# Two reorderings in a fused decoder step: page and value-row loads in attention, sample outputs in the recurrent mixer

## The chip, the cores and the metric

The kernel runs on one core of a Trainium2 chip. The metric is the device time of one execution, in microseconds (us), as the median of several executions. The engines are TensorE (PE in the profile; PEld is its weight load), VectorE (DVE), ScalarE (ACT), GpSimd (POOL) and SyncE (SP), which here only issues DMAs; "SPq" in a row is SP's queue of instructions.

## The reference

One step of a two-layer decoder for a prompt of 1024 tokens and for 8 sample sequences of 4 tokens, which share the weights. Layer 0 mixes with a recurrent state (HGRN2), layer 1 with stick-breaking attention. For the samples, attention also reads 1024 earlier positions of keys and values, gathered from a pool of pages through a page table.

```python
def hgrn2_chunk_step(S, xs):
    ...
    att = jnp.einsum('bthk,bshk,btshk->bhts', q, k, dec)
    intra = jnp.einsum('bhts,bshv->bthv', att, v)
    inter = jnp.einsum('bthk,bhkv->bthv', q * jnp.exp(G), S)
    ...
    return S_new, intra + inter

def sb_block(q, k, v, bias, q_pos, k_pos):
    z = jnp.einsum('bqhd,bkhd->bhqk', q, k) / math.sqrt(SB_HEAD_DIM) + bias
    log_1mb = jnp.where(mask, jax.nn.log_sigmoid(-z), 0.0)
    tail = lax.cumsum(log_1mb, axis=3, reverse=True) - log_1mb
    a = jnp.exp(jnp.where(mask, jax.nn.log_sigmoid(z) + tail, -jnp.inf))
    return jnp.einsum('bhqk,bkhd->bqhd', a, v)

    past_k = cache_k[page_table].reshape(db, n_pages * PAGE_SIZE, SB_HEADS, SB_HEAD_DIM)
    past_v = cache_v[page_table].reshape(db, n_pages * PAGE_SIZE, SB_HEADS, SB_HEAD_DIM)
```

Each mixer is followed by a SwiGLU block and a gated per-layer input. All products are float32; the kernel splits each operand of the projections into a high and a low part and does three matmuls in their place (L1958, L1962, L1963).

## The kernel before

It is written engine by engine; each engine runs its own list of instructions, and semaphores order them. The order on each engine is that of the code.

**The recurrent mixer** (`mix(hd)` on PE, eight heads, about 58 to 746 us). Units of the next projection (`fill(hd, point)`: one or two groups of 24 matmuls over 352 tokens, about 3.9 us each) stand between the steps of a head. After `state_terms(hd)` (L2103) come `fill(hd, 9)`, then `outputs(hd)`: the prompt's outputs into banks 5 and 6 (L2113, L2116; they wait for DVE's states), the samples' outputs into bank 7 (one matmul over 32 columns, L2121, and eight over 4 columns, L2123), the samples' new states (L2128, L2129, which signal `pe_us`), and then `fill(hd, 10)` and `output_sums(hd)`. ACT copies the three outputs (L998) as `pe_o` counts them; DVE squares them (L1560) when all three are copied and `pe_us` has come. For the last head the fills 8 to 11 are empty.

**Attention** (about 1911 to 2297 us). Heads are taken in eight pairs. A pair has 12 prompt steps, numbered here 0 to 11; steps 4 and 5, 6 and 7, 8 and 9, 10 and 11 are query tiles 4 to 7 in two parts. PE does in slot n the scores of step n (L2398), the transposes of the weights of step n-2 (L2376), the values of step n-3 (`prompt_values`, L2465) and one half of a unit of sample pages (L2428 for keys, L2443 for values). A unit is four pages of 512 KB; there are 32, kept in two buffers, so unit u is loaded when both halves of unit u-2 have been used (`half_used`).

**Rows of a pair.** For pair j+1, SP loads its rows of keys (`kT_out`), queries (`qT_scratch`) and values (`vT_out`), 512 KB each, by `load_rows` (L608) into the two halves of `raw`. POOL splits keys and queries (L845, L847; `kq_split` counts), then makes differences of the value rows (`value_steps`, L866, L867; `dv_done`). Only after that does POOL turn to the four output parts of pair j: for each, ACT copies a quarter of bank 5 to `o_pair` (L1308, `o_raw`) and POOL splits it (L881, L883, `o_lo`). There is one `o_pair`, so the copy of part 1 waits until POOL is done with part 0. ACT reaches the copy of part 1 in slot 6. PE's values of query tile 4, in slot 7, wait for that copy.

**SP's order in attention** is that of the loop on L636 to L651: in round j the keys and queries of pair j+1, then its values (behind `kq_split`, since they land where its keys lie), then up to four units of pages, the first of which is unit 4j+2. `load_unit` waits for `half_used` first and then, for each page, reads the page's number from the table (`value_load`, L617) and issues its DMA (L618).

Of the kernel before, what the change touches and what calls it, by code (L numbers as in the profile page):

```python
# [26 lines left out]
ACT = mybir.ActivationFunctionType  # L27
# [5 lines left out]
TP = 1024  # L33
NB, QS = 8, 4
TS = NB * QS
T = TP + TS
# [8 lines left out]
PAIRS = HEADS_B // 2  # L45
HD = 64
NPG = 8
POOLPG = 80
# [28 lines left out]
PAGES = 4  # L77
# [153 lines left out]
def wait(eng, sem, value):  # L231

    if isinstance(value, int) and value <= 0:
        return
    eng.wait_ge(sem, value)


def yoco_step(nc, wstream, xT, pT, state, kT_cache, v_cache, table, lbT, gains, g_on, sb_bias, bias_rows,
              yT, st_prompt, st_sample, kT_out, vT_out):
    with ExitStack() as ctx:  # L240
# [304 lines left out]
        def _(sp):  # L545
# [60 lines left out]
            def load_rows(src, j):  # L606
                n = loads.up()
                sp.dma_start(raw[:, (n - 1) % 2, :], src[j * P:(j + 1) * P, 0:TP]).then_inc(kqv_in[(n - 1) % 2], 16)  # L608

            def load_unit(u):  # L610
                wait(sp, half_used, LANES * (u - 1))
                group, n = divmod(u, 16)
                src = kT_cache if n < 8 else v_cache
                sample, half = (n % 4, 1 - n // 4) if n < 8 else ((n - 8) // 2, n % 2)
                for g in range(PAGES):
                    m = (PAGES * group + sample) * NPG + half * PAGES + g
                    phys = sp.value_load(tbl[0:1, m:m + 1], min_val=0, max_val=POOLPG - 1)  # L617
                    sp.dma_start(pages[:, u % 2, g, :], src[bass.ds(phys, 1), :, :].rearrange("o p c -> (o p) c"))\  # L618
                        .then_inc(page_in[u % 2], 16)

            sp.wait_ge(w_ready, BEFORE - 1)
# [19 lines left out]
            for j in range(PAIRS):  # L641
                if j + 1 < PAIRS:
                    sp.wait_ge(kq_split, 2 * j + 2)
                    load_rows(kT_out, j + 1)
                    sp.wait_ge(dv_done, j + 1)
                    load_rows(qT_scratch, j + 1)
                    sp.wait_ge(kq_split, 2 * j + 3)
                    load_rows(vT_out, j + 1)
                while u < UNITS and u < 4 * j + 6:
                    load_unit(u)  # L650
                    u += 1  # L651

            sp.wait_ge(kq_split, 2 * PAIRS)
            load_slab(0)
# [240 lines left out]
        def _(act):  # L895
# [71 lines left out]
            def mix(hd):  # L967
                last = hd == HEADS_A - 1

                wait(act, s_out, 32 * hd)  # L970
                act.dma_start(S0, state[hd, :, :, :]).then_inc(s0_in, 16)
                act.wait_ge(pe_vt, hd + 1)
                nc.scalar.activation(vtok[:, 0:TILES_A, :], psum[:, 3:5, :].rearrange("p a (c v) -> p (a c) v", c=4),
                                     ACT.Copy)
                nc.scalar.activation(vtok[0:TS, TILES_A, :], bank[7][0:TS, 0:P], ACT.Copy).then_inc(v_tok, 1)
                act.wait_ge(unit_free, X_UNIT[hd, 11])
                nc.scalar.activation(OG[hd % 2], OG[hd % 2], ACT.Silu).then_inc(og_act, 1)
                if not last:
                    queries(hd + 1)

                if hd == 0:
                    act.wait_ge(masks, 1)
                act.wait_ge(pe_lev, LEVELS * hd + LEVELS)
                z = psum[:, 3:5, :].rearrange("p a (c t) -> p (a c) t", c=4)
                nc.scalar.activation(att[0:64, :, 64:128], z[0:64, :, 64:128], ACT.Copy)
                nc.scalar.activation(att[0:32, :, 32:64], z[0:32, :, 32:64], ACT.Copy)
                nc.scalar.activation(att[64:96, :, 96:128], z[64:96, :, 96:128], ACT.Copy).then_inc(att_copied, 1)

                act.wait_ge(pe_kt, hd + 1)
                act.wait_ge(att_done, hd + 1)  # L990
                nc.scalar.activation(kdt[:, 0:TILES_A, :], psum[:, 5:7, :].rearrange("p a (c k) -> p (a c) k", c=4),
                                     ACT.Copy)
                nc.scalar.activation(kdt[0:TS, TILES_A, :], bank[7][0:TS, 0:P], ACT.Copy).then_inc(kd_tok, 1)

                o = Q[hd % 2]
                for n, at in enumerate((slice(0, 512), slice(512, TP), slice(TP, T))):
                    act.wait_ge(pe_o, 3 * hd + n + 1)
                    nc.scalar.activation(o[:, at], bank[5 + n][:, 0:at.stop - at.start], ACT.Copy).then_inc(o_copied, 1)  # L998
                if not last:
                    forget_gate(hd + 1)  # L1000

                act.preload_act_table_set("natural_log_exp_and_others")
                act.wait_ge(pe_osum, hd + 1)
                orst3 = orst.rearrange("p (g t) -> p g t", g=G)
                did(nc.scalar.activation(orst3, psum[:, 5:8, 0:GW], ACT.Ln, bias=c_eps[:, 0:1], scale=1.0 / P))
                nc.scalar.activation(orst, orst, ACT.Exp, scale=-0.5).then_inc(orstd_done, 1)
                act.wait_ge(s_done, TILES_A * (hd + 1))
                act.dma_start(st_prompt[hd, :, :], S[:, 0, :]).then_inc(s_out, 16)
                act.wait_ge(s0_done, hd + 1)
                act.dma_start(st_sample[hd, :, :, :], S0).then_inc(s_out, 16)  # L1010
# [926 lines left out]
        def _(pe):  # L1937
# [98 lines left out]
            def fill(hd, point):  # L2036
                for kind, i in fills(hd)[point]:
                    if kind == "x":
                        x_unit(i % G)
                    elif kind == "c":  # L2040
                        if i % 12 == 0:
                            pe.wait_ge(on_done, hd)
                            at_slab[0] = slab()
                        joint_unit(at_slab[0], i // G % 4, i % G)
                    else:
                        if i == 0:
                            pe.wait_ge(on_done, hd)
                            at_slab[0] = slab()
                        unit_a(at_slab[0], i // G, 0, i % G, False)
# [48 lines left out]
            def state_terms(hd):  # L2098

                pe.wait_ge(att_copied, hd + 1)  # L2100
                pe.wait_ge(kd_tok, hd + 1)
                for c in range(TILES_A):
                    last = mm(bank[3 + c // 4][:, c % 4 * P:(c % 4 + 1) * P], kdt[:, c, :], vtok[:, c, :], start=True,  # L2103
                              stop=True)
                    if c % 4 == 3:
                        last.then_inc(pe_u, 1)

            def outputs(hd):
                q = Q[hd % 2]
                pe.wait_ge(att_done, hd + 1)  # L2110
                for c in range(TILES_A):
                    o = bank[5 + c // 4][:, c % 4 * P:(c % 4 + 1) * P]
                    last = mm(o, vtok[:, c, :], att[:, c, :], start=True, stop=c == 0)  # L2113
                    if c:
                        pe.wait_ge(s_done, TILES_A * hd + c)
                        last = mm(o, S[:, c, :], q[:, c * P:(c + 1) * P], start=False, stop=True)  # L2116
                    if c % 4 == 3:
                        last.then_inc(pe_o, 1)
                pe.wait_ge(s0_in, 16 * (hd + 1))
                o = bank[7]  # L2120
                mm(o[:, 0:TS], vtok[0:TS, TILES_A, :], att_s[0:TS, :], start=True, stop=False)  # L2121
                for b in range(NB):
                    last = mm(o[:, QS * b:QS * b + QS], S0[:, b, :], q[:, TP + QS * b:TP + QS * b + QS], start=False,  # L2123
                              stop=b == NB - 1)
                last.then_inc(pe_o, 1)
                pe.wait_ge(s_done, TILES_A * (hd + 1))
                pe.wait_ge(vb_done, hd + 1)
                mm(bank[3], kdt[0:TS, TILES_A, :], vb[hd % 2][:, 0:4, :], start=True, stop=True)  # L2128
                mm(bank[4], kdt[0:TS, TILES_A, :], vb[hd % 2][:, 4:8, :], start=True, stop=True).then_inc(pe_us, 1)  # L2129
# [7 lines left out]
            def mix(hd):  # L2137
                values_turned(hd)
                for l in range(LOW):
                    low_scores(hd, l)  # L2140
                    fill(hd, l)
                high_scores(hd, 32)
                fill(hd, 6)
                high_scores(hd, 64)
                fill(hd, 7)
                keys_turned(hd)
                fill(hd, 8)
                state_terms(hd)
                fill(hd, 9)
                outputs(hd)  # L2150
                fill(hd, 10)
                output_sums(hd)
                fill(hd, 11)
# [499 lines left out]
```

## Time and profile before

| | us |
|---|---|
| median of 3 executions | 3262.69 (3258.02 to 3269.07) |
| profiled execution, its own time | 3269.23 |
| its span, first to last instruction | 3267.5 |
| PE busy / DVE busy / POOL busy / ACT busy | 3098.6 / 1881.3 / 1577.2 / 700.0 |
| mean granted TensorE clock | 0.97 |

The profile is of one execution. PE is busy for 95% of the span, but a busy PE need not run at full clock: each stretch has its granted clock beside it, 1.00 being 2.4 GHz and 0.50 being 1.2 GHz. Idle time is told with the work that ended it.

### The profile page before, as it was taken

What the parts mean: (1) busy time and instruction counts of PE and PEld (TensorE: products, weight loads), DVE (VectorE), ACT (ScalarE), POOL (GpSimd) and SP (SyncE); (2) the same over time, 40 slices, a digit from 0 to 9 for tenths busy, and PEclk for the clock granted to TensorE, in tenths of its full rate; (3) what the DMA queues carried; (4) which work ended last, traced back from release to release, by engine and by line L of the source; (5) the groups of instructions that cost most, each with busy time, mean ns of one, the idle gap of its engine ahead of it and who ended that gap; (6) DMA issues with size and microseconds to landing.
All of it is one profiled execution on the core that took longest, in us unless ns stands there. A gap on an engine that the chain in (4) does not pass through costs nothing.

```text
span 3267.5 us, 60335 instructions
## 1 busy us (share of the span) xinstructions
PE 3098.6 (95%) x24038; PEld 2914.9 (89%) x24038; DVE 1881.3 (58%) x2725; ACT 700.0 (21%) x1177; POOL 1577.2 (48%) x1376
## 2 busy tenths in 40 slices
PE   7999999988999999999999988999999999999998
PEld 6889888878999999998999965656999999999997
DVE  4664656668755565557431347676176556555675
ACT  3111201114101110114110135565041011001142
POOL 5121212213777777773323344333347787778722
PEclk9999999988999999999999999999999999999999
DMA  3111101101111111111122356565211111111112
GB/s 107 46 41 41 47 33 47 47 28 40 46 39 51 52 51 39 51 51 51 48 85 92 131 198 232 201 221 211 81 40 39 52 45 54 42 51 45 65 39 73
DMA packets 73627, 241.26 MB, mean 74 GB/s; under 512 B 10098, under 2 KB 19314, under 8 KB 73074
## 3 DMA queue, kind: packets, MB, share of 16 engines
q1 hardware_dynamic: 65682, 214.72, 18.5%
q10 hardware_dynamic: 7776, 24.11, 2.0%
q8 instruction: 128, 2.10, 0.3%
q14 instruction: 41, 0.34, 0.0%
HBM read 212.46 MB, written 26.35 MB: 73 GB/s over the span
## 4 chain that ended last, share of the span: by engine, by line
PE 79%; DVE 10%; POOL 4%; DMA 2%; issue 2%; ACT 1%; SPq 1%; POOLq 0%; DVEq 0%; ACTq 0%
PE psum L1958 23%; PE psum L1963 22%; PE psum L1962 22%; DVE xl L1369 2%; PE psum L2465 2%; PE psum L2376 1%; PE psum L2398 1%; DVE h L1360 1%; POOL wl L706 1%; PE psum L2074 1%; DMA raw<-out_kT_out 1%; DMA h<-in_v_cache 1%; PE psum L2428 1%; PE psum L2443 1%; POOL wh L704 1%
## 5 line engine op out<-in xcount | busy, mean ns | idle before, releaser
L1958 PE MATMUL psum<-xh,wh 128*128 128x352 f32 x3392 | 1119.3, 330 | 31.8 <-POOL wl L706 14.2
L1963 PE MATMUL psum<-xh,wl 128*128 128x352 f32 x3392 | 1096.5, 323 | 0.0
L1962 PE MATMUL psum<-xl,wh 128*128 128x352 f32 x3392 | 1096.3, 323 | 0.0
L704 POOL CAST wh<-raw 128x512 fp32r<-128x512 f32 (+1 forms) x340 | 275.1, 809 | 1098.5 <-PE psum L1958 1074.1
L1958 PEld LDWEIGHTS psum<-xh,wh 128*128 128x128 f32 x3392 | 644.0, 190 | 54.1 <-issue 32.3
L1962 PEld LDWEIGHTS psum<-xl,wh 128*128 128x128 f32 x3392 | 645.8, 190 | 2.1
L1963 PEld LDWEIGHTS psum<-xh,wl 128*128 128x128 f32 x3392 | 643.4, 190 | 0.0
L706 POOL TENSOR_TENSOR wl<-raw,wh 128x512 fp32r<-128x512 f32 (+1 forms) x340 | 579.7, 1705 | 27.2
L1958 PE MATMUL psum<-ah,wh 128*128 128x352 f32 x1248 | 420.4, 337 | 45.2 <-DVE h L1360 21.4
L1962 PE MATMUL psum<-al,wh 128*128 128x352 f32 x1248 | 411.2, 330 | 0.0
L1963 PE MATMUL psum<-ah,wl 128*128 128x352 f32 x1248 | 411.2, 329 | 0.0
L1701 DVE TENSOR_TENSOR h<-h,psum 128x352 f32<-128x352 f32 x480 | 247.0, 521 | 186.5 <-PE psum L1963 186.0
L1898 DVE TENSOR_TENSOR_SCAN work<-work 128x512 f32<-128x512 f32 (+4 forms) x204 | 245.9, 1236 | 117.4 <-ACT work L1254 116.5
L1958 PEld LDWEIGHTS psum<-ah,wh 128*128 128x128 f32 x1248 | 241.9, 194 | 61.2 <-DVE h L1360 25.9
L1066 ACT ACTIVATE work<-work 128x352 f32<-128x352 f32 x120 | 60.0, 500 | 973.8 <-DVE work L1674 833.6
L1962 PEld LDWEIGHTS psum<-al,wh 128*128 128x128 f32 x1248 | 242.9, 195 | 0.0
L1963 PEld LDWEIGHTS psum<-ah,wl 128*128 128x128 f32 x1248 | 242.4, 194 | 0.0
L1360 DVE TENSOR_TENSOR h<-h,psum 128x352 f32<-128x352 f32 x192 | 96.5, 517 | 121.9 <-PE psum L1963 121.7
L1407 DVE TENSOR_TENSOR work<-psum,rstd 128x352 f32<-128x352 f32 x96 | 49.5, 522 | 191.1 <-PE psum L1963 143.3
L1958 PE MATMUL psum<-sx,wh 128*128 128x352 f32 x480 | 154.8, 322 | 3.7 <-issue 3.2
L1963 PE MATMUL psum<-sx,wl 128*128 128x352 f32 x480 | 154.9, 323 | 0.0
L1962 PE MATMUL psum<-sx,wh 128*128 128x352 f32 x480 | 154.8, 323 | 0.0
(247 smaller groups left out, 4159.4 us busy)
## 6 DMA issues: line engine op xcount, KB each, us to landing
raw<-in_wstream SPq DMA_DIRECT2D x180, 512.0 KB, 3.2
h<-in_kT_cache SPq DMA_DIRECT2D x64, 512.0 KB, 5.2
h<-in_v_cache SPq DMA_DIRECT2D x64, 512.0 KB, 5.3
work<-in_wstream SPq DMA_DIRECT2D x40, 512.0 KB, 3.6
h<-in_xT SPq DMA_DIRECT2D x3, 1408.0 KB, 11.2
out_kT_out<-work ACTq DMA_DIRECT2D x8, 528.0 KB, 2.7
out_vT_out<-work ACTq DMA_DIRECT2D x8, 528.0 KB, 2.7
qT_scratch<-work ACTq DMA_DIRECT2D x8, 528.0 KB, 2.7
```

The costliest lines, as they stand in the source:

```text
L704: nc.gpsimd.tensor_copy(hi, src).then_inc(split_hi, 1)
L706: nc.gpsimd.tensor_tensor(lo, src, flat(hi), ALU.subtract).then_inc(w_ready, 1)
L1066: nc.scalar.activation(gate_s[:, cols(g)], gate_s[:, cols(g)], ACT.Silu).then_inc(gate_act, 1)
L1360: nc.vector.tensor_tensor(h[:, n, cols(g)], h[:, n, cols(g)], b[:, 0:GW], ALU.add)\
L1369: nc.vector.scalar_tensor_tensor(xl[:, k, cols(g)], h[:, k, cols(g)], gain[:, gi, k:k + 1], flat(xh[:, k, cols(g)]), ALU.mult, ALU.subtract)\
L1407: nc.vector.tensor_tensor(dst[:, cols(g)], bank[(units.n - 1) % G][:, 0:GW], rstd[:, cols(g)], ALU.mult)\
L1701: nc.vector.tensor_tensor(h[:, n, cols(g)], h[:, n, cols(g)], DOWN[u % 5], ALU.add) .then_inc(unit_free, 1)
L1898: nc.vector.tensor_tensor_scan(keep, keep, keep, 1.0 if s.first else before[:, e, :], ALU.mult, ALU.bypass).then_inc(scan_done if s.sample ...
L1958: ins = mm(out, wh[:, slot, ws], mh, start=first, stop=False, skip_group_check=resumed)
L1962: mm(out, wh[:, slot, ws], ml, start=False, stop=False, skip_group_check=resumed)
L1963: return mm(out, wl[:, slot, ws], mh, start=False, stop=last, skip_group_check=resumed)
L2465: last = mm(bank[5][r, at], v8[:, s.pair % 2, v:v + HD], wT[:, o % 2, e, c * P:(c + 1) * P], start=s.first and c == 0, stop=s.last and c = ...
```

## The change

Two independent edits.

On SP, `load_unit` reads its four page numbers first, then waits, then issues its four DMAs. In round j, the first unit of pages (unit 4j+2) is issued ahead of the value rows of pair j+1; it used to follow them. On PE, the samples' outputs become a function of their own, called after `state_terms` and ahead of `fill(hd, 9)`; ACT copies them first.

```diff
             def load_unit(u):
-                wait(sp, half_used, LANES * (u - 1))
                 group, n = divmod(u, 16)
...
+                m = (PAGES * group + sample) * NPG + half * PAGES
+                phys = [sp.value_load(tbl[0:1, m + g:m + g + 1], min_val=0, max_val=POOLPG - 1) for g in range(PAGES)]
+                wait(sp, half_used, LANES * (u - 1))
                 for g in range(PAGES):
-                    m = (PAGES * group + sample) * NPG + half * PAGES + g
-                    phys = sp.value_load(tbl[0:1, m:m + 1], min_val=0, max_val=POOLPG - 1)
-                    sp.dma_start(pages[:, u % 2, g, :], src[bass.ds(phys, 1), :, :].rearrange("o p c -> (o p) c"))\
+                    sp.dma_start(pages[:, u % 2, g, :], src[bass.ds(phys[g], 1), :, :].rearrange("o p c -> (o p) c"))\
                         .then_inc(page_in[u % 2], 16)
...
                     load_rows(qT_scratch, j + 1)
+                if u < UNITS:
+                    load_unit(u)
+                if j + 1 < PAIRS:
                     sp.wait_ge(kq_split, 2 * j + 3)
                     load_rows(vT_out, j + 1)
-                while u < UNITS and u < 4 * j + 6:
-                    load_unit(u)
-                    u += 1
+                for v in range(u + 1, min(u + 4, UNITS)):
+                    load_unit(v)
+                u += 4
...
-                for n, at in enumerate((slice(0, 512), slice(512, TP), slice(TP, T))):
+                for n, (b, at) in enumerate(((7, slice(TP, T)), (5, slice(0, 512)), (6, slice(512, TP)))):
...
                 state_terms(hd)
+                sample_outputs(hd)
                 fill(hd, 9)
                 outputs(hd)
```

`sample_outputs` holds the nine matmuls that stood in `outputs` behind the prompt's, with the same waits.

On SP, round 0 of attention, before: the value rows stand ahead of the page reads, and the wait for used pages at the first read.

```order
L608 DMA raw<-out_kT_out 128x1024 [waits kq_split,stg_out1,stg_out0]
L608 DMA raw<-qT_scratch 128x1024 [waits dv_done]
L608 DMA raw<-out_vT_out 128x1024 [waits kq_split]
L617 TENSOR_LOAD tbl [waits half_used]
L617 ISA x2
L618 ISA
L618 DMA h<-in_kT_cache 128x1024
```

The same place in the changed kernel; between the first and second piece lie three more reads, between the second and third three more page DMAs.

```order
L608 DMA raw<-out_kT_out 128x1024 [waits kq_split,stg_out1,stg_out0]
L608 DMA raw<-qT_scratch 128x1024 [waits dv_done]
L615 TENSOR_LOAD tbl
...
L618 ISA [waits half_used]
L618 DMA h<-in_kT_cache 128x1024
...
L608 DMA raw<-out_vT_out 128x1024 [waits kq_split]
```

The load of the value rows has moved behind a wait for PE and behind four page DMAs; the reads have moved ahead of that wait.

On PE, before, in head 1: the samples' outputs (L2121, L2123) stand between the prompt's outputs and the samples' states.

```order
L2113 MATMUL psum<-work 128x128
L2116 MATMUL psum<-work 128x128
L2121 MATMUL psum<-work 128x32
L2123 MATMUL psum<-work 128x4 x8
L2128 MATMUL psum<-work 128x512
L2129 MATMUL psum<-work 128x512
L1958 MATMUL psum<-xh,wh 128x352
```

After the change they follow the state terms (now L2106), with a projection unit behind them.

```order
L2106 MATMUL psum<-work 128x128 x8
L2117 MATMUL psum<-work 128x32
L2119 MATMUL psum<-work 128x4 x8
L1961 MATMUL psum<-xh,wh 128x352
L1965 MATMUL psum<-xl,wh 128x352
```

The nine matmuls have moved one unit and the prompt's outputs ahead; nothing else on PE has moved.

## Rows read from the trace of the kernel before

**Rows 1.** Waits of PE in attention: us in total, times, longest.

```profile
PE psum L2443 <- DMA h<-in_v_cache: 16.0, 4, 6.0
PE psum L2465 <- ACT vnT L1308: 9.0, 3, 4.9
```

**Rows 2.** Timeline of PE: start, us, instruction, idle before it in brackets.

```profile
1942.35 0.44 PE L2465 MATMUL psum<-work 128*64 128x128 f32 x4
...
1986.38 0.69 PE L2465 MATMUL psum<-work 128*64 128x128 f32 x4 [3.72 <-ACT vnT L1308]
...
2035.10 1.94 PE L2443 MATMUL psum<-h,work 128*32 128x128 f32 x32 [5.42 <-DMA h<-in_v_cache]
...
2130.05 0.44 PE L2465 MATMUL psum<-work 128*64 128x128 f32 x4 [0.43 <-ACT vnT L1308]
```

**Rows 3.** Timeline of PE: second use of units 0, 4, 8 and 16.

```profile
1933.20 1.07 PE L2428 MATMUL psum<-h,qblk 128*32 128x512 f32 x8
...
1973.25 1.06 PE L2428 MATMUL psum<-h,qblk 128*32 128x512 f32 x8
...
2019.17 1.08 PE L2443 MATMUL psum<-h,work 128*32 128x128 f32 x32
...
2118.89 1.06 PE L2428 MATMUL psum<-h,qblk 128*32 128x512 f32 x8
```

**Rows 4.** Timeline of POOL: value rows used in rounds 0, 1 and 4; part 0 split.

```profile
1931.21 0.85 POOL L866 COPY work<-raw 128x1 f32<-128x1 f32 x1
...
1936.23 0.73 POOL L883 TENSOR_TENSOR xl<-vnT,xh 128x256 fp32r<-128x256 f32 x1
...
1980.81 1.11 POOL L866 COPY work<-raw 128x1 f32<-128x1 f32 x1
...
2124.20 0.32 POOL L866 COPY work<-raw 128x1 f32<-128x1 f32 x1
```

**Rows 5.** Timeline of ACT: its copy of part 1 in pair 0 and pair 1.

```profile
1939.56 0.38 ACT L1308 ACTIVATE vnT<-psum 128x256 f32<-128x256 f32 x1
...
1985.85 0.38 ACT L1308 ACTIVATE vnT<-psum 128x256 f32<-128x256 f32 x1 [6.85 <-POOL xl L883]
```

**Rows 6.** Timeline of SP's queue: value rows of round 0; pages of rounds 1, 2.

```profile
1926.94 0.33 SPq L608 DMA_DIRECT2D raw<-out_vT_out  x1
...
1977.62 15.73 SPq L618 DMA_DIRECT2D h<-in_kT_cache  x8
...
2026.01 32.10 SPq L618 DMA_DIRECT2D h<-in_v_cache  x16
```

**Rows 7.** Issue to landing, key rows of round 0, nothing else in flight.

```profile
DMA to landing us min/median/max: 3.5/3.5/3.5
```

**Rows 8.** The same, query rows of round 0, issued 0.39 us behind the keys.

```profile
DMA to landing us min/median/max: 4.4/4.4/4.4
```

**Rows 9.** The same, the seven value rows of rounds 0 to 6.

```profile
DMA to landing us min/median/max: 3.0/3.2/3.4
```

**Rows 10.** The same, the six key rows of rounds 1 to 6, behind four pages.

```profile
DMA to landing us min/median/max: 6.1/6.7/7.1
```

**Rows 11.** SP's reads of page numbers for one unit: min/median/max ns.

```profile
L617 SPq TENSOR_LOAD <-tbl x4: 268/268/270, 1989.0 to 1992.3; - x4
```

**Rows 12.** Busy time by stretch: from:to, us, PE, PEld, DVE, ACT, POOL, PEclk, DMA.

```profile
1986.40:1993.00 6.60, 6.60 (x40) 3.72 (x40) 4.28 (x4) 3.56 (x6) 1.02 (x2) 0.51 0.38 96
...
203.83:207.22 3.39, 3.39 (x6) 1.02 (x5) 0.00 (x0) 3.24 (x4) 0.00 (x0) 0.56 0.00 0
665.29:667.27 1.98, 1.98 (x6) 0.73 (x5) 0.00 (x0) 1.84 (x3) 0.00 (x0) 1.00 0.00 0
207.15:213.03 5.88, 5.88 (x26) 5.88 (x26) 4.04 (x4) 0.68 (x1) 0.00 (x0) 0.67 0.00 0
153.10:156.40 3.30, 3.30 (x74) 3.24 (x69) 2.44 (x5) 0.00 (x0) 0.00 (x0) 0.50 0.42 151
```

**Rows 13.** Timeline of PE: the samples' outputs of head 1.

```profile
201.95 1.95 PE L2123 MATMUL psum<-work 128*128 128x4 f32 x16
```

More of the change, by code:

```diff
@@ L995, in mix @@
                 o = Q[hd % 2]
-                for n, at in enumerate((slice(0, 512), slice(512, TP), slice(TP, T))):
+                for n, (b, at) in enumerate(((7, slice(TP, T)), (5, slice(0, 512)), (6, slice(512, TP)))):
                     act.wait_ge(pe_o, 3 * hd + n + 1)
-                    nc.scalar.activation(o[:, at], bank[5 + n][:, 0:at.stop - at.start], ACT.Copy).then_inc(o_copied, 1)
+                    nc.scalar.activation(o[:, at], bank[b][:, 0:at.stop - at.start], ACT.Copy).then_inc(o_copied, 1)
                 if not last:
@@ L2106, in state_terms, with sample_outputs @@
                         last.then_inc(pe_u, 1)
+            def sample_outputs(hd):
+                q = Q[hd % 2]
+                pe.wait_ge(att_done, hd + 1)
+                pe.wait_ge(s0_in, 16 * (hd + 1))
+                o = bank[7]
+                mm(o[:, 0:TS], vtok[0:TS, TILES_A, :], att_s[0:TS, :], start=True, stop=False)
+                for b in range(NB):
+                    last = mm(o[:, QS * b:QS * b + QS], S0[:, b, :], q[:, TP + QS * b:TP + QS * b + QS], start=False,
+                              stop=b == NB - 1)
+                last.then_inc(pe_o, 1)
             def outputs(hd):
@@ L2118, in outputs @@
                         last.then_inc(pe_o, 1)
[L2119 to L2125, printed above, removed]
                 pe.wait_ge(s_done, TILES_A * (hd + 1))
```

## The prediction, made before the changed kernel was run

> **What bounds the kernel now.** TensorE is busy for 95% of the span, so I read who ends its idle time, stage by stage. In attention the view of waits puts two causes first: PE waits for pages of the value cache four times, 16.0 us, and three times, 9.0 us, for ACT's copy of an output part [rows 1]. The timeline of PE gives each its place [rows 2]. The page stalls (5.42 in pair 2, 4.15 in pair 3, 5.97 in pair 6, 0.48 in pair 7; the sum is that of rows 1) stand before the first half of unit 4j+2, in slot 6. The others (3.72 in pair 1, 0.43 in pair 4, 4.87 in pair 5) stand in slot 7, before the values of query tile 4. Behind the second kind is a chain: POOL splits part 0 only after the value rows of the next pair, ACT's copy of part 1 waits for POOL (idle for 6.85 us in pair 1 [rows 5]), and PE for ACT. A stall costs more than its length: after it the granted clock is 0.51 for 6.6 us of dense work [rows 12]. I price this at 2.4 us a stall, an estimate: half of the 6.6 is the most, and the five stalls above 3 us are followed by 26.4 us of work near 0.50 in all, so 12 us together. Stalls 25.0 and clock 12.2 make 37.2 us that this edit could touch.
>
> **What SP's edit gives.** A page number's read occupies 268 ns [rows 11], a fourth of the 1.1 us from page to page (four pages take 3.3 us from first to last issue). With the reads ahead of the wait, four DMAs leave within some 2 us. The first unit of a round no longer waits for the value rows: in round 2 its buffer was free when the second half of unit 8 ended, at 2020.25 [rows 3], and its first page was issued at 2026.01 [rows 6]; in round 1, 1974.3 against 1977.62. The pages of unit 10 landed at 2035.1. From release plus 9 us they land at 2029.3, when PE, which stood idle from 2029.68, asks for them; the same holds in pairs 3, 6 and 7. So the 16.0 us of page stalls go. I count that as certain.
>
> **What it costs, and who waits behind it.** The value rows now stand behind a wait for PE and behind 2 MB of pages. Two bounds for their landing, from the release on. Below: a lone load of 512 KB takes 3.5 us [rows 7], the next, issued 0.39 us later, lands 1.3 us behind it [rows 8]; five loads back to back thus need 3.5 + 4 x 1.25, with 0.2 to the first issue 8.7 us. Above: key rows behind four pages took 6.7 us (6.1 to 7.1) from their own issue [rows 10], which came 3.7 us after the first page's: 10.6 us with the 0.2. I take 9.3 and nearer to the lower end, since the DMAs will stand as close as those of rows 7 and 8. Loaded alone the value rows took 3.2 us [rows 9].
>
> By the Trainium skill, DMA: Bandwidth & Descriptors, Specifications, HBM limits one core to some 358 GB/s. An estimate from that page: 2.62 MB take 7.3 us, with the 2.2 us that a lone load needs beyond its share 9.7; the sum below would be 3 us higher. No row here shows a rate for five loads issued so closely.
>
> POOL has been taking the value rows up (L866) at 1931.21, 1980.81, 2124.20 in rounds 0, 1, 4 [rows 4], and at 2028.40, 2074.67, 2169.92, 2216.41 in rounds 2, 3, 5, 6. The releases are at 1934.3, 1974.3, 2020.3, 2119.95 in rounds 0, 1, 2, 4 [rows 3] and 2067.9, 2162.1, 2208.3 in 3, 5, 6. Release plus 9.3 gives 1943.6, 1983.7, 2029.6, 2077.2, 2129.3, 2171.4, 2217.6: later than before by 12.4, 2.9, 1.2, 2.5, 5.1, 1.4 and 1.2 us. That the keys of the pair are issued 2.4 us earlier (they follow the last unit of the round before) gives nothing, as the value rows now come last.
>
> From L866 on POOL needs 4.0 to 5.7 us until part 0 is split (1931.21 to 1936.96 in pair 0 [rows 4]), less while DVE stands; ACT's copy and PE's start add 0.6. The stalls in slot 7 then are:
> pair 0: 1943.6 + 4.2 + 0.6 = 1948.4, where PE came at 1942.35 [rows 2] and ACT at 1939.56 without waiting [rows 5]: 6.1, a new stall;
> pair 1: 3.72 + 2.9 = 6.6; pair 4: 0.43 + 5.1 = 5.5; pair 5: 4.87 + 1.4 = 6.3;
> pairs 2, 3, 6: the page stall had covered this wait. Without it PE reaches slot 7 one page half, one set of scores and one of transposes (1.0 + 0.9 + 1.0 us) after the old stall began, at 2032.6, 2080.2, 2220.6. ACT's copies ended at 2034.2, 2080.2, 2222.2 and now end later by the above: stalls of 2.9, 2.6, 2.9.
> The sum is 32.9 us against 25.0: +7.9. For the clock I take 2.5 in each of the four long stalls and half of it in the three of 2.6 to 2.9: 13.8 against 12.2, +1.6. SP's edit: **+9.5 us**. The sum moves 7 us for each us in the landing: +5.3 at 8.7, +18.6 at 10.6.
>
> **The samples' outputs.** The nine matmuls last 2.2 us, mostly 1.95 us for the eight of 4 columns [rows 13], before and after; PE did not idle for the states ahead of them. In heads 0 to 6 a unit follows them now as before, and `output_sums` keeps its place, so the order itself gives nothing. In head 7 the sums wait for DVE's squares, these for `pe_us`, and the work up to `pe_us` is the same in another order: nothing either. ACT's last copy is now 0.60 us for 512 columns where it was 0.20 for 32; it ends before `pe_us`, which hides it.
>
> What can change is the clock. In heads 0 to 5 it falls behind the narrow matmuls: the two that follow run at 0.56 and take 3.39 us, the same pair in head 6 at 1.00 takes 1.98; the unit behind them takes 5.88 for 3.9 at 0.67 [rows 12]. That is 1.4 + 1.8 = 3.2 us a head, 19 us in this execution. After the change a dense unit follows the narrow matmuls. The nearest row is a fall behind idle time with dense work after it: 3.30 us at 0.50 [rows 12], which costs 1.7. So 1.5 us a head, 9 us in an execution like the profiled one; if no fall came it were 19, if the falls stay and others are added nothing. The Trainium skill (TensorE: Matmul & The Clock Gate, Part 1) says that where the clock changes varies from run to run. Head 6 of this trace, without a fall, and the 11 us between the shortest and longest execution agree with that. I take half of the 9: **-4.5 us**.
>
> **The sum.** The profiled execution's own time, 3269.23, lies 6.5 us above the median. Against it the change gives 3269.2 + 9.5 - 9 = 3269.7; against the median 3262.7 + 9.5 - 4.5 = **3267.7**, with about 7 us to either side for the landing and the clock. A measurement of this kernel can tell some 0.3%, 9.8 us, from no change, and this is less.
>
> **Rivals.**
> *The value rows come late enough to make it slower.* One mechanism: their landing behind four pages, in rounds 0, 1 and 4 above all. It passes 0.3% from 10.0 us on (9.5 + 7 x 0.7 - 4.5 = 9.9). For it: all key rows behind four pages were above that, counted from the first page [rows 10]. Against it: their pages were issued 1.1 us apart. At 10.6: 3262.7 + 18.6 - 4.5 = 3277.
> *The value rows do not queue behind the pages.* If they land 3.3 us after their own issue, which comes 2.2 us after the release or when the keys are split, the stalls are 3.0, 2.9, 0, 0.1, 1.7, 2.5, 0: 10.2 for 25.0, and with about 7 us of clock SP's edit gives 22 us: 3236. Against it speaks that the same rows took 3.2 us alone while key rows took 6.7 behind pages [rows 9, 10].
> The Trainium skill (DMA: Bandwidth & Descriptors, Queues, rings and completion order) has each engine take a ring's work in order, and all SP's loads use one; the trace agrees, so this has a small chance.
> *The clock stays up in the mixer.* The falls behind the narrow matmuls vanish: 10 us on average over executions for 4.5, with a landing at 8.7 us 3262.7 + 5.3 - 10 = 3258.
>
> **Chances.** Forecast 0.52, late value rows 0.24, value rows in time 0.12, clock stays up 0.12. Of the forecast's own spread a tenth lies beyond 9.8 us above: slower 0.24 + 0.06 = 0.30, faster 0.12 + 0.02 = 0.14, within 0.3% 0.56. The range of 3248 to 3280 leaves out the case of 3236 and the tail above.
>
> **What would show it.** In the profile after: page waits on L2443 near nothing; PE's waits for ACT's `o_pair` copy in all of pairs 0 to 6, some 33 us, the longest new one in pair 0; value rows landing 6 to 7.5 us after their own issue; in the mixer, falls of the clock ahead of or in the unit of `fill(hd, 9)` and none in the samples' states. The forecast is wrong if value rows land within 4 us, if pair 0 does not stall, or if the mixer's time moves by over 10 us.

## The result and the profile after

| | before | after |
|---|---|---|
| median of 8 executions, us | 3262.42 (3257.11 to 3269.26) | 3248.06 (3240.23 to 3264.00) |
| profiled execution, its own time, us | 3269.23 | 3240.23 |
| its span, us | 3267.5 | 3238.5 |
| recurrent mixer ends at, us | 746.2 | 716.2 |
| attention, us | 386.3 | 389.2 |

The ratio is 0.9966, interval [0.995, 0.9981]: faster by 0.34%, or 11 us by the ratio and 14.4 by the medians. The forecast was 3267.7, slower by 5. The profiled execution of after is the fastest of its eight, that of before among the slowest, so the two spans differ by 29 us where the medians differ by 14; a stage read from the two traces has to be read with that in mind.

The engines of after, from the page: busy us, share of the span, instructions. PE was busy for 3098.6 before; the work is the same, so 33 us of busy time have gone, and the mean granted clock is 0.98 for 0.97.

```profile
PE 3065.6 (95%) x24038; PEld 2890.1 (89%) x24038; DVE 1872.6 (58%) x2725; ACT 699.1 (22%) x1177; POOL 1568.3 (48%) x1376
```

**Attention, as forecast.** The view of PE's waits in attention of after: the value-page waits of [rows 1] are gone, and the waits for ACT's output copy have gone from 9.0 us in three to 28.5 in seven.

```profile
PE psum L2474 <- ACT vnT L1311: 28.5, 7, 6.1
```

The timeline of PE gives them pair by pair, 0 to 6 (against [rows 2], where pair 0 had none, pair 1 had 3.72 and pair 4 had 0.43).

```profile
1916.25 0.69 PE L2474 MATMUL psum<-work 128*64 128x128 f32 x4 [6.07 <-ACT vnT L1311]
...
1963.82 0.70 PE L2474 MATMUL psum<-work 128*64 128x128 f32 x4 [5.42 <-ACT vnT L1311]
...
2011.53 0.44 PE L2474 MATMUL psum<-work 128*64 128x128 f32 x4 [2.43 <-ACT vnT L1311]
...
2054.73 0.44 PE L2474 MATMUL psum<-work 128*64 128x128 f32 x4 [2.05 <-ACT vnT L1311]
...
2102.22 0.70 PE L2474 MATMUL psum<-work 128*64 128x128 f32 x4 [4.16 <-ACT vnT L1311]
...
2151.08 0.70 PE L2474 MATMUL psum<-work 128*64 128x128 f32 x4 [5.89 <-ACT vnT L1311]
...
2199.05 0.44 PE L2474 MATMUL psum<-work 128*64 128x128 f32 x4 [2.46 <-ACT vnT L1311]
```

The chain behind the first one, POOL's timeline in pair 0 of after (as [rows 4] of before). POOL stands idle for 12.96 us until the value rows are there, makes their differences, and only then splits part 0 (L884, L886).

```profile
1912.45 0.19 POOL L869 COPY work<-raw 128x1 f32<-128x1 f32 x1 [12.96 <-DMA raw<-out_vT_out]
1912.59 1.89 POOL L870 TENSOR_TENSOR work<-raw 128x1023 f32<-128x1023 f32 x1
1914.43 0.40 POOL L884 CAST xh<-vnT 128x256 fp32r<-128x256 f32 x1
1914.90 0.72 POOL L886 TENSOR_TENSOR xl<-vnT,xh 128x256 fp32r<-128x256 f32 x1
```

ACT's copy of part 1 waits for that (as [rows 5]; there it came at 1939.56 without waiting), and PE, at 1916.25, for ACT.

```profile
1915.72 0.38 ACT L1311 ACTIVATE vnT<-psum 128x256 f32<-128x256 f32 x1 [8.54 <-POOL xl L886]
```

The value rows' way from their own issue to landing, all seven (against 3.0/3.2/3.4 in [rows 9]):

```profile
DMA to landing us min/median/max: 6.0/7.7/8.2
```

**The mixer, not as forecast.** The windows view over the mixer, before and then after: length, busy us of PE, PEld, DVE, ACT and POOL, granted clock, DMA share, GB/s.

```profile
60.00:746.00 686.00, 629.23 (x6838) 580.66 (x6837) 398.61 (x616) 109.54 (x140) 138.44 (x72) 0.92 0.12 41
```

```profile
60.00:716.00 656.00, 599.61 (x6846) 558.89 (x6845) 396.90 (x616) 109.55 (x140) 139.85 (x72) 0.97 0.12 43
```

The same matmuls, 29.6 us less busy time, the clock at 0.97 for 0.92: the stage is 30 us shorter, and nearly all of it is clock. The groups of the mixer by line and form show where part of it went. Before, the samples' states (L2128, L2129), us busy and mean ns of one behind the bar:

```profile
L2129 PE MATMUL psum<-work 32*128 32x512 f32 x16 | 13.7, 952 | 0.0
L2128 PE MATMUL psum<-work 32*128 32x512 f32 x16 | 12.2, 851 | 0.0
```

After, the same states (now L2136, L2137), and the narrow matmuls, whose time is what it was ([rows 13] has one head's):

```profile
L2119 PE MATMUL psum<-work 128*128 128x4 f32 x128 | 15.6, 254 | 0.0
...
L2136 PE MATMUL psum<-work 32*128 32x512 f32 x16 | 9.0, 640 | 0.0
...
L2137 PE MATMUL psum<-work 32*128 32x512 f32 x16 | 8.1, 587 | 0.0
```

25.9 us have become 17.1. In head 1 of after, the stretch of the narrow matmuls, the unit behind them and the states (windows view, columns as above) ran at full clock throughout; in before the states ran at 0.56 and the unit behind them at 0.67 [rows 12].

```profile
192.95:194.90 1.95, 1.95 (x18) 1.95 (x18) 1.70 (x6) 0.00 (x0) 0.00 (x0) 1.00 0.00 0
...
202.70:204.05 1.35, 1.35 (x5) 0.35 (x3) 0.00 (x0) 1.33 (x2) 0.00 (x0) 1.00 0.00 0
```

So in this profile no fall of the clock came behind the narrow matmuls, where the prediction had counted on one a head. The profiles of the five other kernels with the new order, told of below, show that such falls do not vanish altogether: in ten of their 40 heads the clock falls in the unit right behind the narrow matmuls. Head 0 of "part 0 first, rows first" is one of them; its narrow matmuls end at 122.93 (windows view):

```profile
124.30:127.70 3.40, 3.40 (x14) 3.40 (x13) 0.00 (x0) 0.00 (x0) 2.56 (x2) 0.50 0.00 0
```

In all 48 heads of the new order the states themselves ran at 1.00. In the four profiles of the old order the clock fell within 2.5 us of the end of the narrow matmuls in 28 of 32 heads.

### The profile page after: what moved, and what is told of

It is laid out like the page before. It is cut to its first block, busy times and chain, and to the rows that moved or that the text cites. A ratio compares the mean times of both kernels' runs of the same rounds, so it can differ in the third digit from the quotient of the medians.

```text
span 3238.5 us, 60343 instructions
## 1 busy us (share of the span) xinstructions
PE 3065.6 (95%) x24038; PEld 2890.1 (89%) x24038; DVE 1872.6 (58%) x2725; ACT 699.1 (22%) x1177; POOL 1568.3 (48%) x1376
## 4 chain that ended last, share of the span: by engine, by line
PE 78%; DVE 10%; POOL 4%; DMA 3%; issue 2%; ACT 2%; SPq 0%; POOLq 0%; DVEq 0%; ACTq 0%
PE psum L1961 23%; PE psum L1966 22%; PE psum L1965 22%; DVE xl L1372 2%; DMA raw<-out_vT_out 2%; PE psum L2474 2%; PE psum L2385 1%; PE psum L2407 1%; POOL wl L709 1%; DMA raw<-out_kT_out 1%; DVE h L1363 1%; PE psum L2077 1%; PE psum L2437 1%; POOL wh L707 1%; PE psum L2452 1%
## 5 line engine op out<-in xcount | busy, mean ns | idle before, releaser
L1901 DVE TENSOR_TENSOR_SCAN work<-work 128x512 f32<-128x512 f32 (+4 forms) x204 | 236.8, 1193 | 130.3 <-ACT work L1257 129.9
```

What stands on the lines that cost most here:

```text
L1901: nc.vector.tensor_tensor_scan(keep, keep, keep, 1.0 if s.first else before[:, e, :], ALU.mult, ALU.bypass).then_inc(scan_done if s.sample ...
```

## The experiments

Each ratio is against runs of before on the same chip; "us" is the difference of the two medians, which strays from the ratio by up to 3 us. L-numbers in a row are those of its own kernel. "Mixer" is the time at which the mixer ends, "attention" the length of that stage, both from the one profiled execution; "half clock" is the time in the mixer at a granted clock of 0.5. "Copy" and "pages" are PE's waits in attention for ACT's copy and for value pages.

| run | ratio [interval] | us | mixer | half clock | attention | copy | pages |
|---|---|---|---|---|---|---|---|
| before | 1 | 0 | 746.2 | 112 | 386.3 | 9.0 | 16.0 |
| after | 0.9966 [0.995, 0.9981] | -14.4 | 716.2 | 38 | 389.2 | 28.5 | 0 |
| SP's edit alone | 1.0016 [1.0005, 1.0027] | +4.0 | 737.9 | 79 | 385.6 | 25.9 | 0 |
| samples' outputs alone | 0.996 [0.9946, 0.9974] | -15.9 | 719.6 | 45 | 385.6 | 8.8 | 17.5 |
| reads alone | 1.0 [0.9989, 1.0011] | -0.1 | 739.8 | 79 | 379.3 | 2.8 | 14.3 |
| unit first alone | 1.0043 [1.0027, 1.0058] | +12.7 | 735.9 | 76 | 396.1 | 32.6 | 2.0 |
| behind the unit | 0.9962 [0.9944, 0.9981] | -13.0 | 721.2 | 38 | 384.0 | 9.8 | 14.6 |
| no narrow | 0.9911 [0.9884, 0.9937] | -31.3 | 705.8 | 50 | 382.8 | 8.7 | 15.9 |
| no narrow, moved | 0.9894 [0.9868, 0.9919] | -35.1 | 705.3 | 34 | 385.4 | 8.7 | 17.0 |
| part 0 first | 0.9843 [0.9816, 0.9869] | -50.9 | 721.9 | 55 | 351.1 | 2.3 | 0 |
| part 0 first, rows first | 0.9927 [0.9913, 0.994] | -22.4 | 732.5 | 72 | 375.1 | 1.6 | 15.7 |
| first where it pays | 0.9921 [0.9908, 0.9935] | -26.6 | 729.7 | 66 | 368.6 | 12.6 | 0 |
| reads and samples | 0.9939 [0.9925, 0.9952] | -20.9 | 729.2 | 66 | 381.5 | 4.9 | 15.6 |

### The two edits apart

SP's edit alone, without the samples' outputs:

```diff
+                phys = [sp.value_load(tbl[0:1, m + g:m + g + 1], min_val=0, max_val=POOLPG - 1) for g in range(PAGES)]
+                wait(sp, half_used, LANES * (u - 1))
...
+                if u < UNITS:
+                    load_unit(u)
+                if j + 1 < PAIRS:
                     sp.wait_ge(kq_split, 2 * j + 3)
                     load_rows(vT_out, j + 1)
...
+                for v in range(u + 1, min(u + 4, UNITS)):
+                    load_unit(v)
+                u += 4
```

> The kernel before with SP's edit alone (page numbers read ahead of the wait, the first unit of a round ahead of the value rows); PE and ACT as before. Theory A (the gain of the changed kernel comes from the mixer, where the granted clock stays up once the samples' outputs have moved; SP's edit only turns page waits into waits behind the value rows): attention 389 us against 386, no page waits, seven waits of some 28 us for ACT's output copy, time 3265, within 3 us of the kernel before plus 3. Rival B (SP's edit brings the gain): 3248.

The samples' outputs alone, SP as before:

```diff
                 state_terms(hd)
+                sample_outputs(hd)
                 fill(hd, 9)
                 outputs(hd)
```

> The kernel before with the samples' outputs moved ahead of the projection unit, SP as before. Theory A: the whole gain and 3 us more, 3245 (3240 to 3252), attention 386 us with its 16 us of page waits, and the stretch up to 750 us shorter by 15 to 30 us with fewer us at half clock (112 in the profile before, 38 in that of the changed kernel). Rival B: 3262.

Measured: +4.0 us for SP's edit and -15.9 for the samples' outputs. Their sum, -11.9, agrees with the -14.4 of both within the intervals, so no effect of one edit on the other is seen, as the prediction had it. With SP's edit alone the states of head 1 again ran below full clock behind the narrow matmuls (windows view):

```profile
203.85:206.85 3.00, 3.00 (x6) 0.83 (x5) 0.00 (x0) 2.86 (x4) 0.00 (x0) 0.63 0.00 0
```

All of the gain thus comes from the edit priced at -4.5. Where SP's +4.0 arises this profile does not show: its attention is 385.6 us, no longer than before, with 25.9 us of waits for the copy against 25.0 of both kinds before.

### SP's edit in its two parts

The reads of page numbers ahead of the wait, the order of loads as before:

```diff
-                wait(sp, half_used, LANES * (u - 1))
...
+                phys = [sp.value_load(tbl[0:1, m + g:m + g + 1], min_val=0, max_val=POOLPG - 1) for g in range(PAGES)]
+                wait(sp, half_used, LANES * (u - 1))
```

> The kernel before, with only the four page numbers read ahead of the wait; value rows stay ahead of the pages. Pages land 1 to 1.5 us sooner after their release and the next pair's keys are issued 2.4 us sooner: page waits 16.0 to about 13 us, the waits of 3.7 and 4.9 us behind the value rows to 2 and 3 us. Time 3255 (3250 to 3260). If the loads are bound by bandwidth alone: 3261.

The first unit ahead of the value rows, with the reads as before:

```diff
+                if u < UNITS:
+                    load_unit(u)
+                if j + 1 < PAIRS:
                     sp.wait_ge(kq_split, 2 * j + 3)
                     load_rows(vT_out, j + 1)
-                while u < UNITS and u < 4 * j + 6:
-                    load_unit(u)
-                    u += 1
+                for v in range(u + 1, min(u + 4, UNITS)):
+                    load_unit(v)
+                u += 4
```

> The kernel before, with only the order changed: the first unit of a round ahead of the value rows, page numbers still read behind the wait. The value rows leave 2.3 us later than with both parts. Theory: each wait in slot 7 is 0.7 to 1.5 us longer than in the changed kernel (28.5 us in seven), so 34 to 39 us, no page waits, time 3270 to 3275. If the landing is bound by bandwidth: as with both, 3265.

The order alone costs 12.7 us, a little more than expected, with 32.6 us of waits for ACT's copy: the bill for overtaking the value rows. The reads alone were expected to save and gave nothing in the median, though in the profiled execution attention was 7 us shorter. Its waits in attention:

```profile
PE psum L2443 <- DMA h<-in_v_cache: 14.3, 3, 5.5
...
PE psum L2465 <- ACT vnT L1308: 2.8, 3, 1.2
```

A second measurement of the reads, on top of the samples' outputs:

```diff
+                phys = [sp.value_load(tbl[0:1, m + g:m + g + 1], min_val=0, max_val=POOLPG - 1) for g in range(PAGES)]
+                wait(sp, half_used, LANES * (u - 1))
...
+                sample_outputs(hd)
                 fill(hd, 9)
```

> The samples' outputs moved and the page numbers read ahead of the wait, value rows ahead of the first unit as before. With the reads alone the profile had attention at 379 us, 7 less than before, but the medians were equal. If the 7 us are real: 3248 - 7 = 3241. If they were an accident of that profile: 3248, with attention at 386.

0.9939 against 0.996 without the reads is 7 us; and SP's whole edit (1.0016) against the order alone (1.0043) is 9 us. The value of the reads is thus some 7 to 9 us in two of three comparisons and within 3.6 us of nothing in the third. Which it is stays open: from one kernel to the next the mixer's clock alone moves by as much.

### What the clock hangs on

The samples' outputs moved only half as far: behind the unit of `fill(hd, 9)`, ahead of the prompt's outputs.

```diff
                 state_terms(hd)
                 fill(hd, 9)
+                sample_outputs(hd)
                 outputs(hd)
```

> The kernel before, with the samples' outputs moved only half as far: behind the projection unit of point 9 and ahead of the prompt's outputs. SP as before. Theory A1 (it suffices that the narrow matmuls no longer stand ahead of the samples' states, which run over 32 rows): as with the full move, 3248. Theory A2 (the narrow matmuls need a dense projection unit right behind them): part of the falls stays, 3255 to 3263.

-13.0 us: the half move gives what the whole one gives, within the intervals. Here the narrow matmuls are followed by the prompt's outputs, 128 rows by 128 columns, and only then by the states. Both stretches of head 1 (windows view; the narrow and the prompt's outputs, then the states) are at full clock:

```profile
198.25:203.50 5.25, 5.25 (x47) 5.17 (x46) 0.00 (x0) 0.79 (x2) 0.00 (x0) 1.00 0.32 103
203.55:205.50 1.95, 1.95 (x6) 0.70 (x5) 0.00 (x0) 1.83 (x2) 0.00 (x0) 1.00 0.00 0
```

The states of the other seven heads ran at 1.00 too; one head of the eight (head 5) has a fall in the prompt's outputs, 1.3 us behind its narrow matmuls. What matters most is the pair: narrow matmuls directly ahead of the states, which use 32 rows. With it 28 of 32 heads have a fall; without it, in this run and the six with the whole move, 11 of 56.

The narrow matmuls taken away, in the old place; this kernel leaves the earlier states' part out of the samples' outputs:

```diff
                 o = bank[7]
-                mm(o[:, 0:TS], vtok[0:TS, TILES_A, :], att_s[0:TS, :], start=True, stop=False)
-                for b in range(NB):
-                    last = mm(o[:, QS * b:QS * b + QS], S0[:, b, :], q[:, TP + QS * b:TP + QS * b + QS], start=False,
-                              stop=b == NB - 1)
-                last.then_inc(pe_o, 1)
+                mm(o[:, 0:TS], vtok[0:TS, TILES_A, :], att_s[0:TS, :], start=True, stop=True).then_inc(pe_o, 1)
```

> The kernel before without the eight matmuls over 4 columns in each head (the state's part of the samples' outputs is left out, so its samples are wrong; the prompt's part is whole). Their own time is 8 x 1.9 = 15 us. Theory A (they are what makes the clock fall in the mixer): 15 us and the falls behind them too, 3264 - 15 - 15 = 3234, half-clock time up to 750 us from 79 to 112 down to some 40. If the falls have another cause: 3249.

-31.3 us. The narrow matmuls themselves lasted 15.6 us in the eight heads; the other 15.7 are put down to what they did to the clock, about what the move gave (15.9). The interval is wide: 20.6 to 37.9 us, so 5 to 22 for this rest. The states of all eight heads are at full clock; those of head 1, directly behind the 32-column matmul now:

```profile
195.95:197.95 2.00, 2.00 (x7) 0.75 (x6) 0.00 (x0) 1.97 (x4) 0.00 (x0) 1.00 0.00 0
```

The same matmuls left out, and the one that is left moved as in the change:

```diff
                 state_terms(hd)
+                sample_outputs(hd)
                 fill(hd, 9)
```

> The same matmuls left out, with what is left of the samples' outputs (one matmul over 32 columns a head) at the new place. SP as before. Theory A: once the narrow matmuls are gone the move gives nothing, so the same time as with them left out at the old place within 4 us (3234). If the move gains by the order alone, 16 us less than at the old place.

-35.1 us, 3.8 below the run before it; the six executions are 3228.1 to 3231.1 us, those of the run before 3229.0 to 3241.2. The move gives 15.9 us with the narrow matmuls and some 4 without them. So most of the gain comes from where they stand, not from the move of the wait for `s0_in` or from ACT's other order; whether the last 4 us are theirs is within the noise. Which property of theirs does it (4 columns, or a new weight tile for each) was not separated.

### The chain behind the value rows

If the price of the new order is that part 0's split stands behind the value rows on POOL, POOL should take part 0 first. With the whole change:

```diff
                     split_pair(j + 1)
-                    value_steps(j + 1)
                 for out in range(PAIRS // 2 * j, PAIRS // 2 * (j + 1)):
                     part = out % (PAIRS // 2)
+                    if part == 1 and j + 1 < PAIRS:
+                        value_steps(j + 1)
```

> The changed kernel, with one more change on POOL: output part 0 of a pair is split ahead of the differences of the next pair's value rows. Theory A (ACT and through it PE wait for part 0, and part 0 for the value rows): the seven waits behind ACT's output copy, 28.5 us in the profile of the changed kernel, vanish, and some 10 us of half clock with them: attention 350 to 357 us against 389, time 3211 (3205 to 3222). Rival C (another wait takes their place, as of DVE's scans or of pages): attention 370 to 385, time 3235 or more.

3213.8 us, the fastest of the kernels that compute everything: 0.9843 [0.9816, 0.9869]. Its waits in attention, and attention as a whole (windows view; 389.2 us at 0.94 in after):

```profile
PE psum L2475 <- ACT vnT L1312: 2.3, 2, 1.2
```

```profile
1886.00:2237.10 351.10, 331.89 (x4121) 227.61 (x4121) 259.31 (x250) 213.29 (x371) 141.74 (x106) 0.98 0.64 238
```

Its POOL in pair 0: part 0 is split (L885, L887) while the value rows are still under way, and POOL waits for them afterwards, with the part already handed on.

```profile
1909.05 1.11 POOL L885 CAST xh<-vnT 128x256 fp32r<-128x256 f32 x1 [1.28 <-ACT vnT L1312]
1910.24 0.73 POOL L887 TENSOR_TENSOR xl<-vnT,xh 128x256 fp32r<-128x256 f32 x1
1918.10 0.19 POOL L869 COPY work<-raw 128x1 f32<-128x1 f32 x1 [7.13 <-DMA raw<-out_vT_out]
```

The same kernel with the value rows loaded first again, as before:

```diff
-                if u < UNITS:
-                    load_unit(u)
-                if j + 1 < PAIRS:
                     sp.wait_ge(kq_split, 2 * j + 3)
                     load_rows(vT_out, j + 1)
-                for v in range(u + 1, min(u + 4, UNITS)):
-                    load_unit(v)
-                u += 4
+                while u < UNITS and u < 4 * j + 6:
+                    load_unit(u)
+                    u += 1
```

> The changed kernel with POOL splitting part 0 ahead of the value rows' differences, and the value rows ahead of the first unit on SP again (page numbers still read ahead of the wait). Theory A: the waits behind the output copy stay away, but the first unit waits for the value rows, so the page waits of some 14 us in three or four places are back with their falls of the clock: attention 351 + 14 + 6 = 371, time 3214 + 20 = 3234. If POOL's order alone had given it all: 3214.

The page waits are back:

```profile
PE psum L2450 <- DMA h<-in_v_cache: 15.7, 3, 6.3
```

The four kernels that have both the reads and the samples' outputs form a square:

| ratio | value rows first | unit of pages first |
|---|---|---|
| POOL: value rows first | 0.9939 | 0.9966 |
| POOL: part 0 first | 0.9927 | 0.9843 |

On its own, SP's new order costs 9 us (0.0027 of 3262), with intervals that just touch, and POOL's gains 4, which their overlap does not tell from nothing; together they gain 31. With part 0 first on POOL, SP's order is thus worth 27 us, and here the intervals are far apart. Two chains lead to nearly the same instruction of PE, one over the pages and one over the value rows. Shortening one leaves PE waiting for the other.

Last, the new order only in the rounds whose pages had been late (2, 3, 6 and, without a load of rows, 7), POOL as before:

```diff
-                if u < UNITS:
+                if u < UNITS and j % 4 >= 2:
                     load_unit(u)
...
-                for v in range(u + 1, min(u + 4, UNITS)):
+                for v in range(u + (j % 4 >= 2), min(u + 4, UNITS)):
```

> The changed kernel with the first unit of pages ahead of the value rows only in rounds 2, 3, 6 and 7 (where PE waited for pages), and behind them in rounds 0, 1, 4 and 5. Theory A: waits for the output copy 0, 1.2, 2.4, 2.1, 0.4, 1.2, 2.5, some 10 us against 28.5, two falls of the clock fewer at least: attention 370 to 375 us, time 3248 - 15 = 3233 (3228 to 3240).

```profile
PE psum L2474 <- ACT vnT L1311: 12.6, 6, 3.7
```

-26.6 us, 12 more than the change itself, with 12.6 us of waits for the copy instead of 28.5: in rounds 0, 1, 4 and 5, where no page had been late, the new order had only cost.

## Why the prediction was wrong, by its steps

**The page stalls go: right.** 16.0 us became nothing. The pages' first issue came 0.16 us after the buffer's release and the fourth 1.7 to 2.4 us after it, as forecast (within some 2 us).

**The value rows land 9.3 us after the release: right in its bounds.** In rounds 0 to 6 of after they landed 9.85, 9.86, 9.99, 10.46, 9.53, 10.34 and 9.22 us after it; the bounds were 8.7 and 10.6. The value taken was 0.6 too low. Counted from their own issue they took 7.7 us in the median and up to 8.2, longer than the 6 to 7.5 expected. By the Trainium skill's limit for one core (DMA: Bandwidth & Descriptors, Specifications) the estimate had been 9.7, though its terms, 7.3 and 2.2, make 9.5; with a median of 9.86 the trace is near either. The rival in which the rows do not queue behind the pages (3.3 us from their own issue) falls: 6.0 is the least.

**New waits in slot 7 of pairs 0 to 6: right in place and pattern, too high in size.** Forecast 6.1, 6.6, 2.9, 2.6, 5.5, 6.3, 2.9, together 32.9; measured 6.07, 5.42, 2.43, 2.05, 4.16, 5.89, 2.46, together 28.5. Pair 0's match is luck, three misses that cancel: the rows came 0.55 us later than taken, POOL's way from the first touch of the rows to the split part took 3.2 us where 4.2 had been taken, and PE came to slot 7 7.6 us after the release where it had been 8.05. L866 was 0.85 us before and L869 is 0.19 now.

**SP's edit +9.5: right in sign, too high.** It measured +4.0, interval +1.6 to +8.8. In the profile of after the stalls gave +3.5 for +7.9, and the clock's +1.6 did not come: attention has 44 us at half clock before and after. In that of SP's edit alone the stalls gave +0.9, so the 4.0 is not traced to its parts. This miss, 5 us, is smaller than the next.

**The samples' outputs -4.5: the step that failed.** The prediction took two discounts from the 19 us that it read from the falls of heads 0 to 5. The first was that "after the change a dense unit follows the narrow matmuls", and that a fall there costs 1.7 of 3.2 us, in each of the six heads. The price of such a fall holds: the one shown above is 3.4 us at half clock, and so costs 1.7. Their number does not: after has none in eight heads, and the six profiles of the new order have ten in 48, not six in eight. The half move shows why: what brought most of the falls about was not the narrow matmuls alone but these with the 32-row states right behind them. Head 7, which the prediction put at nothing, has a fall behind its narrow matmuls in all four profiles of the old order (in before at the end of the states, which ran at 0.87) and in none of the new.

The second discount was the half, taken since executions differ. They do: the four profiled executions with the old order and the narrow matmuls end the mixer at 735.9 to 746.2 us, and the six with the new one at 716.2 to 732.5. But the means are 740 and 725, 15 us apart, and the fall behind the narrow matmuls stood in seven of eight heads in each of the four. So the half was not the share of executions that have the falls. -15.9 was measured by the medians, -13 by the ratio. The prediction had itself named a mixer that moves by over 10 us as a sign of being wrong.

The Trainium skill (TensorE: Matmul & The Clock Gate, Part 1) says that where the clock changes varies from run to run; the traces agree: the head without a fall is head 6 in before and head 4 in the three other profiles of the old order. That is no reason to halve a cause that acts in seven of eight heads of every profile.

**The rivals.** "The clock stays up in the mixer" had the right mechanism at a chance of 0.12, and 3258 for its time, since it averaged 19 to 10 and charged 5.3 for SP's edit. With the unhalved 19 and the measured 4 it would have given 3248. That sum hits by some luck, as 19 is more than the edit gave; but the falls it counts were there in the rows of before. The late value rows (3277) were to decide from 10.0 us on: rounds 3 and 5 were beyond it, the median was not, and POOL's shorter way took the price down.

**The sum.** 3262.7 + 4.0 - 15.9 = 3250.8 against 3248.1 measured. Of the miss of 20 us, 11 are the samples' outputs, 5 SP's edit, and the rest is the measurement's.

**What stays open.** The profile of before overstates the gain. Half clock in the mixer went from 112 to 38 us, of which stretches that began within 2.5 us of the end of the narrow matmuls had 54 in before and none in after. Over all profiles these had 41 to 54 us in the four of the old order, 47 on average, and 0 to 14 in the six of the new, 6 on average. The rest went the other way on average: 27 to 58 us in the old order (58 in before), 40 on average, and 38 to 62 in the new, 51 on average. At half of itself for each microsecond at half clock, the most that it can cost, that is 20.7 us saved and 5.8 lost: 15 us, as the mixer's ends have it. Why the clock falls elsewhere in the mixer, and whether it does so more in the new order or the spread of the profiles makes it look so, was not traced.

## What to carry to other kernels

Before a transfer is put ahead of another, follow the overtaken one to whoever uses it, and look at what stands behind that use on its engine: here one change of POOL's order turned some 9 us that the new order of loads cost into 27 that it gained. If a fall of the clock recurs at the same instructions in most repetitions, it belongs to these instructions and their neighbours; price it whole, and judge an edit by the pair of neighbours that it breaks up. Where executions vary, count in how many repetitions and profiles the fall stands, and weigh it by that count and not by a half.

## What the runs showed of the hardware that was not expected

- Eight matmuls of 4 columns (1.95 us), directly ahead of the samples' states, 32 rows by 512 columns, were followed by a fall of the granted clock in seven of eight heads in each of four profiles, with no idle time of PE ahead. With matmuls of 128 rows and 128 columns between the two, one head of eight had a fall and the states ran at 1.00 in all. Without the narrow ones the states, right behind a 32-column matmul, ran at 1.00 in all eight as well.
- Five loads of 512 KB issued within 2.1 us of the release: in round 0 of after, pages landed 3.7, 5.0, 7.1 and 8.6 us after the release and the value rows at 9.85. A step is 1.25 to 2.1 us, more uneven than the 1.3 us between two loads in [rows 7, 8].
- The same copy of one column on POOL took 0.19 us in the median of after's eight (L869, up to 1.06) and 0.72 in that of before's (L866, 0.19 to 1.12). The sum had taken the longer times; what makes them long was not tested.
